# Router logits of the last token tile from rows before their scaling, and one value per slot in the slot table

## The diff under test

The last tile's residual is multiplied by the gain alone, in halves of 512 columns (`last_by_gain`). TensorE turns each half (`last_turn`), ScalarE copies it to a buffer of its own (`last_copy` to `hT4`), and TensorE makes the logits from these rows that are not yet divided by their root (`last_logits`). VectorE multiplies the 36 logits of the tile by the inverse root when it copies them at the head of `route`. The rows themselves are multiplied in place once both halves are turned, and stored from there. The turns ahead of the router read 128 neighbouring columns instead of every eighth one, and the router weights are loaded in the matching order. The slot table's inversion sums one value per slot, twice the token plus the choice; the token is that value shifted right by one.

```diff
@@ load_router
-                sp.dma_start(wr[:, :, 0:4], a["moe_router_group"][l].rearrange("(p c) n -> p c n", c=C)).then_inc(s_wr, 16)
-                sp.dma_start(wr[:, :, 4:36], a["moe_router_expert"][l].rearrange("(p c) n -> p c n", c=C)).then_inc(s_wr, 16)
+                sp.dma_start(wr[:, :, 0:4], a["moe_router_group"][l].rearrange("(c p) n -> p c n", c=C)).then_inc(s_wr, 16)
+                sp.dma_start(wr[:, :, 4:36], a["moe_router_expert"][l].rearrange("(c p) n -> p c n", c=C)).then_inc(s_wr, 16)
@@ GpSimd, ahead of the first gather
-                pool.wait_ge(s_tp, NT * (2 * l + 2))
+                pool.wait_ge(s_tp, (2 * NT - 1) * (l + 1))
+                pool.wait_ge(s_rt4, 2 * (l + 1))
@@ ScalarE
+            def last_copy(l, hf):
+                act.wait_ge(s_rt4, 2 * l + hf + 1)
+                copy(hT4[:, 4 * hf:4 * hf + 4, :], ps[hf][:, :].rearrange("p (c t) -> p c t", c=4)[:, :, 0:TS]).then_inc(s_rc4, 1)
...
                 for j in range(NT):
+                    if n == 3 and j == NT - 1:
+                        last_copy(1, 0)
                     if not ahead:
                         square(n, j, before(j))
                     elif j + 1 < NT:
                         square(n, j + 1, before(j + 1))
-                    if n < 4:
+                    if n == 3 and j == NT - 1:
+                        last_copy(1, 1)
+                    elif n < 4:
                         hT_copy(n, j)
...
             hT_copy(1, 3, 2)
+            last_copy(0, 0)
             square(1, 4, 10)
-            hT_copy(1, 4, 0)
+            last_copy(0, 1)
@@ VectorE, norm_tile
+                if n in (1, 3) and j == NT - 1:
+                    dve.wait_ge(s_gx, n + 1)
+                    dve.wait_ge(s_rt4, n + 1)
+                    dve.tensor_scalar(row(n, j)[0:r, :], row(n, j)[0:r, :], st[0:r, 14 + j:15 + j], None, ALU.mult).then_inc(s_h, 1)
+                    return
...
+            def last_by_gain(n, hf):
+                cols = slice(hf * 512, hf * 512 + 512)
+                if hf == 0:
+                    dve.wait_ge(s_tp, TURNS[n] + 3)
+                    dve.wait_ge(s_hst[0], 16 * (3 * (n // 2) + 2))
+                dve.wait_ge(s_res, (9 + hf, 20 + 5 * hf)[n // 2])
+                dve.tensor_tensor(row(n, 4)[0:TS, cols], x[0:TS, 4, cols], gain[0:TS, cols], ALU.mult).then_inc(s_gx, 1)
...
             tile_add(8)
+            last_by_gain(1, 0)
             tile_add(9)
+            last_by_gain(1, 1)
             norm_tile(1, 4)
@@ VectorE, dense_out
                     dve.tensor_tensor(xs, xs, out_bank(n)[0:r, :], ALU.add).then_inc(s_res, 1)
+                    if n == 2 * NT - 1:
+                        last_by_gain(3, 1)
                     if hf:
                         norm_tile(2 * k + 1, j)
+                    if n == 2 * NT - 2:
+                        last_by_gain(3, 0)
@@ VectorE, route
-                link(dve.tensor_copy(ls, logit_bank[l][:, 0:180].rearrange("p (j n) -> p j n", j=NT)))
+                dve.tensor_copy(ls[:, 0:4, :], logit_bank[l][:, 0:144].rearrange("p (j n) -> p j n", j=4))
+                link(dve.tensor_scalar(ls[:, 4, :], logit_bank[l][:, 144:180], st[:, 18:19], None, ALU.mult))
...
                 for h in range(2):
-                    for k in range(2):
-                        ins = dve.tensor_tensor(sval[:, h, :, :, k], ohh, parts[:, h, :, k:k + 1].to_broadcast([P, 2 * NT, NPB]), ALU.mult)
+                    ins = dve.tensor_tensor(sval[:, h], ohh, parts[:, h].unsqueeze(2).to_broadcast([P, 2 * NT, NPB]), ALU.mult)
                 ins.then_inc(s_slot, 1)
                 dve.wait_ge(s_tab, l + 1)
-                dve.tensor_scalar(tab[:, :, :], ps[5][:, 192:192 + 2 * NPB].rearrange("p (q v) -> p q v", v=2), float(OOB), None,
-                                  ALU.add).then_inc(s_tabc, 1)
+                link(dve.tensor_scalar(tab[:, :, 1], ps[5][:, 192:192 + NPB], float(OOB), None, ALU.add))
+                dve.tensor_scalar(tab[:, :, 0], tab[:, :, 1], 1, None, ALU.logical_shift_right).then_inc(s_tabc, 1)
@@ TensorE
                 for c in range(C):
-                    ins = turn(ps[low + c // 4][:, (c % 4) * P:(c % 4) * P + r], row(n, j)[0:r, c:D:C], r)
+                    src = row(n, j)[0:r, c * P:(c + 1) * P] if n in (1, 3) else row(n, j)[0:r, c:D:C]
+                    ins = turn(ps[low + c // 4][:, (c % 4) * P:(c % 4) * P + r], src, r)
...
+            def last_turn(l, hf):
+                pe.wait_ge(s_gx, 2 * l + hf + 1)
+                if hf == 0:
+                    pe.wait_ge(s_ht, TURNS[2 * l + 1] + 3)
+                for c in range(4):
+                    ins = turn(ps[hf][:, c * P:c * P + TS], row(2 * l + 1, 4)[0:TS, (4 * hf + c) * P:(4 * hf + c + 1) * P], TS)
+                ins.then_inc(s_rt4, 1)
+
+            def last_logits(l, hf):
+                pe.wait_ge(s_rc4, 2 * l + hf + 1)
+                for c in range(4 * hf, 4 * hf + 4):
+                    ins = pe.matmul(logit_bank[l][0:TS, 144:180], hT4[:, c, :], wr[:, c, :], start=(c == 0), stop=(c == C - 1))
+                if hf:
+                    ins.then_inc(s_lg, 1)
+
+            def last_tiles(l):
+                last_turn(l, 0)
+                logits(l, 3)
+                last_turn(l, 1)
+                last_logits(l, 0)
+                last_logits(l, 1)
...
             norm_turn(1, 3, 2)
-            logits(0, 3)
-            norm_turn(1, 4, 0)
-            logits(0, 4)
+            last_tiles(0)
...
-                logits(k, NT - 2)
-                norm_turn(2 * k + 1, NT - 1)
-                logits(k, NT - 1)
+                last_tiles(k)
...
-                        ins = pe.matmul(ps[5][:, 192:192 + 2 * NPB], ohl[0:r, i, :], sval[0:r, h, i].rearrange("p q v -> p (q v)"),
+                        ins = pe.matmul(ps[5][:, 192:192 + NPB], ohl[0:r, i, :], sval[0:r, h, i],
                                         start=(i == 0 and h == 0), stop=(i == 2 * NT - 1 and h == 1))
```

More of the change, by code:

```diff
@@ L56 @@
                   ("iota", P), ("egrp", NE), ("base", NE), ("rcnt", NG * 16),
-                  ("parts", 8 * NT)]:
+                  ("parts", 4 * NT)]:
     CON[_name] = (_at, _at + _w)
@@ L85, in constants @@
     put("rcnt", np.concatenate([1.0 / np.minimum(np.arange(16) + 1, 2 << g) for g in range(NG)]))
-    parts = np.zeros((P, 2, NT, 2, 2), np.float32)
+    parts = np.zeros((P, 2, NT, 2), np.float32)
     for j in range(NT):
         for k in range(2):
-            parts[:, 0, j, k, 0], parts[:, 1, j, k, 0] = T0[j] - OOB, r
-            parts[:, 0, j, k, 1], parts[:, 1, j, k, 1] = 2 * T0[j] - OOB, 2 * r + k
+            parts[:, 0, j, k], parts[:, 1, j, k] = 2 * T0[j] - OOB, 2 * r + k
     put("parts", parts.reshape(P, -1))
@@ L185, in build @@
         hTn = mid[:, 5120:6144].rearrange("p (c t) -> p c t", c=C)
-        junk = mid[:, 6144:7168]
+        junk = mid[:, 6144:6656].bitcast(BF16)
+        hT4 = mid[:, 6656:7168].rearrange("p (c t) -> p c t", c=C)
         ckr = mid[:, 2048:2304]
@@ L246, in build @@
         ohh = rcut(2 * NT * NPB, 2 * NT)
-        sval = rcut(4 * NT * NPB).bitcast(BF16).rearrange("p (h a q v) -> p h a q v", h=2, a=2 * NT, q=NPB)
+        sval = rcut(2 * NT * NPB).bitcast(BF16).rearrange("p (h a q) -> p h a q", h=2, a=2 * NT)
         slh = rcut(2 * 2 * NT).rearrange("p (h a) -> p h a", h=2)
@@ L258, in build @@
         s_eps = sem("eps_set")
+        s_gx, s_rt4, s_rc4 = sem("last_rows_by_gain"), sem("last_rows_turned"), sem("last_rows_copied")
+        TURNS = (0, NT, 2 * NT - 1, 3 * NT - 1)
         s_hi, s_lo, s_hl = sem("weights_high"), sem("weights_low"), sem("hT_low_written")
@@ L529, in link @@
                 pool.wait_ge(s_pc, done[0])
-            pool.memset(st[:, 36:46], 1.0).then_inc(s_eps, 1)
+            pool.memset(st[:, 18:46], 1.0).then_inc(s_eps, 1)
             pool.memset(eps[:, 0:1], 1e-6).then_inc(s_eps, 1)
@@ L642, in _ @@
                     for j in range(NT):
-                        hT_low(j, s_ht, 2 * NT)
+                        hT_low(j, s_ht, TURNS[2])
                     pool.wait_ge(s_lo, 2)
@@ L682, in hT_copy @@
             def hT_copy(n, j, low=None):
-                act.wait_ge(s_tp, NT * n + j + 1)
+                act.wait_ge(s_tp, TURNS[n] + j + 1)
                 if n in (1, 3):
@@ L946, in norm_tile @@
                 inverse_root(r, st[0:r, j:j + 1], st[0:r, 5 + j:6 + j], 1e-6, st[0:r, 14 + j:15 + j])
+                if n in (1, 3) and j == NT - 1:
[3 more added lines that the diff above has]
+                    return
                 if j >= 2 and n < 4:
-                    dve.wait_ge(s_tp, NT * n + j - 1)
+                    dve.wait_ge(s_tp, TURNS[n] + j - 1)
                 if j >= 2 and n in (1, 3):
@@ L1172, in route @@
                                        slh[:, 0].unsqueeze(2).to_broadcast([P, 2 * NT, NPB]), ALU.is_equal))
-                parts = c_("parts", 2).rearrange("p h (a v) -> p h a v", v=2)
+                parts = c_("parts", 2)
```

(27 more changed lines are left out.)

## The program it belongs to

```python
def rmsnorm(x, g):
    y = x * lax.rsqrt(jnp.mean(x * x, axis=-1, keepdims=True) + RMS_EPS)
    return y * g

def hier_moe(h, w_rg, w_re, w_gate, w_up, w_down):      # h = rmsnorm(x, norm_ffn[layer])
    lg = jnp.einsum('nd,dg->ng', xt, w_rg)              # 4 groups
    g_sel = jnp.argmax(lg, axis=-1)
    le = jnp.einsum('nd,de->ne', xt, w_re)              # 32 experts
    ...
    top_v, top_j = lax.top_k(le_g, 2)                   # two experts in the chosen group
    ...
    return routed_experts(...)                          # (silu(x @ w_gate) * (x @ w_up)) @ w_down, gated
```

## Where the time went without the edit

| what | value |
|---|---|
| median of 3 runs | 1137.75 us |
| lowest, highest | 1133.67, 1138.25 us |
| the profiled execution's own time | 1137.98 us |
| its span | 1136.1 us |
| mean granted TensorE clock, of full speed | 0.916 |
| TensorE matmul, busy share of the span | 81% |
| VectorE, ScalarE, GpSimd, busy share | 32%, 24%, 16% |
| HBM read and written over the span | 260 GB/s |
| chain that ended last: TensorE, DMA, VectorE, ScalarE | 58%, 23%, 7%, 4% |

### Its profile

The page is one execution under the profiler, slowest core; times in us unless marked ns, Lnnn a source line. Parts: engine busy times, 40 slices in busy tenths (PEclk is TensorE's granted clock), DMA queues, the critical chain, the costliest instruction groups (busy, mean ns, idle before and its releaser), DMA issues.

```text
span 1136.1 us, 12504 instructions
## 1 busy us (share of the span) xinstructions
PE 925.9 (81%) x4500; PEld 517.2 (46%) x4500; DVE 361.4 (32%) x902; ACT 274.2 (24%) x580; POOL 184.5 (16%) x260
## 2 busy tenths in 40 slices
PE   6999989999929997778756999999569987778750
PEld 4566545455524433233225789978424433233220
DVE  3048994343360110011029164423421110010017
ACT  4132234455402111011024432312211111011012
POOL 0000710000011221110102433330012211110110
PEclk9999998999958999899886999999669999999895
DMA  8210133400378999999976322045669999999926
GB/s 263 89 59 1 59 124 128 169 19 19 145 294 324 370 419 422 421 421 418 420 255 193 107 61 100 25 201 204 250 230 415 375 421 421 421 421 419 387 111 230
DMA packets 65784, 279.19 MB, mean 246 GB/s; under 512 B 14813, under 2 KB 21853, under 8 KB 39242
## 3 DMA queue, kind: packets, MB, share of 16 engines
q1 hardware_dynamic: 55946, 259.68, 58.1%
q0 software_dynamic: 9792, 18.90, 4.5%
HBM read 269.28 MB, written 26.03 MB: 260 GB/s over the span
## 4 chain that ended last, share of the span: by engine, by line
PE 58%; DMA 23%; DVE 7%; ACT 4%; POOL 4%; issue 3%; SPq 1%; POOLq 0%; ACTq 0%; DVEq 0%
DMA ring<-in_moe_w_up 20%; PE bank L1602 16%; PE bank L1336 12%; PE bank L1325 8%; PE bank L1301 5%; PE bank L1707 5%; PE bank L1615 4%; PE bank L1384 3%; PE bank L1448 1%; PE bank L1496 1%; POOL mid L548 1%; DVE mid L951 1%; SPq L365 1%; PE bank L1463 1%; PE bank L1722 1%
## 5 line engine op out<-in xcount | busy, mean ns | idle before, releaser
L1602 PE MATMUL bank<-ring,mid 128*64 128x512 f32 x992 | 249.2, 660 | 57.5 <-DMA ring<-in_moe_w_up 53.6
L1602 PEld LDWEIGHTS bank<-ring,mid 128*64 128x64 f32 x992 | 84.0, 151 | 219.6 <-issue 207.7
L652 ACT ACTIVATE mid<-bank 128x512 f32<-128x512 f32 (+6 forms) x182 | 84.7, 508 | 265.1 <-PE bank L1615 124.1
L1301 PE MATMUL bank<-con,mid 128*128 128x128 f32 (+2 forms) x614 | 97.3, 299 | 48.5 <-DVE mid L951 32.7
L1615 PE MATMUL bank<-ring,mid 128*64 128x512 f32 x496 | 113.3, 597 | 18.6 <-issue 12.9
L1301 PEld LDWEIGHTS bank<-con,mid 128*128 128x128 f32 (+2 forms) x614 | 80.2, 186 | 94.8 <-issue 49.2
L1203 DVE TENSOR_TENSOR mid<-mid,bank 128x256 f32<-128x256 f32 x32 | 13.5, 421 | 312.3 <-ACT mid L849 312.3
L1336 PE MATMUL bank<-dw,hT 128*128 128x402 f32 (+1 forms) x384 | 105.4, 458 | 0.6 <-PE bank L1336 0.6
L849 ACT ACTIVATE mid<-bank 128x256 f32<-128x256 f32 x32 | 12.3, 385 | 287.4 <-PE bank L1602 287.4
L1336 PEld LDWEIGHTS bank<-dw,hT 128*128 128x128 f32 (+1 forms) x384 | 57.6, 177 | 41.4 <-issue 7.2
L1615 PEld LDWEIGHTS bank<-ring,mid 128*64 128x64 f32 x496 | 39.0, 136 | 71.6 <-issue 71.6
(11 more groups left out here) (203 smaller groups left out, 1167.4 us busy)
## 6 DMA issues: line engine op xcount, KB each, us to landing
ring<-in_moe_w_gate SPq DMA_DIRECT2D x62, 1024.0 KB, 12.2
ring<-in_moe_w_up SPq DMA_DIRECT2D x62, 1024.0 KB, 15.6
ring<-in_moe_w_down SPq DMA_DIRECT2D x62, 1024.0 KB, 17.9
dw<-in_gm_w_in SPq DMA_DIRECT2D x4, 2048.0 KB, 19.8
ring<-y_rows SPq DMA_DIRECT2D x8, 1024.0 KB, 7.8
dw<-in_par_w_in SPq DMA_DIRECT2D x4, 1608.0 KB, 9.1
dw<-in_par_w_out SPq DMA_DIRECT2D x2, 2048.0 KB, 8.4
hT<-in_moe_w_down SPq DMA_DIRECT2D x4, 1024.0 KB, 13.5
```

The costliest lines, as they stand in the source:

```text
L652: return act.activation(dst, src, ACT.Copy, scale=scale)
L1301: return pe.transpose(dst, src, ident[0:k, 0:k])
L1602: ins = pe.matmul(ps[2 + b][64 * k:64 * k + 64, :].rearrange("p (w n) -> p w n", w=2), xT[:, b, c, 64 * k:64 * k + 64], w[:, k, :, c, :], ...
```

## A guess before measuring

The prediction took both router stages as bound by a serial chain with no engine full. Gains of 2.7 + 1.35 + 1.1, about 5.2 us, were to reach the end: 1132.4 us, range 1128.5 to 1136.5.

## On the chip

The edit saved 0.52% of the run time.

| | before | changed |
|---|---|---|
| median of 12 runs each | 1138.0 us | 1130.64 us |
| lowest, highest | 1133.67, 1140.72 us | 1126.5, 1134.66 us |
| ratio, 95% interval | 1 | 0.9948 (0.9932 to 0.9964) |
| span of the profiled execution | 1136.1 us | 1128.3 us |

The kernel became faster by 0.52%, 5.9 us by the ratio (4.1 to 7.7); the two medians lie 7.4 us apart. The predicted 1132.4 us lies 1.8 us above the measured median, and the range 1128.5 to 1136.5 holds it.

What follows compares the result with a forecast made beforehand.

Steps and rivals of the forecast that it cites:

- That it would reach the end: Before the gather lands, DMA engines mostly idle (share 0.29) await expert buffers, so an earlier first pair moves the weight stream.
- Layer 0, forecast 2.7 us: Layer 0 router stage: last tile's logits end near 315.5 instead of 318.4; 2.7 us in the sum.
- Layer 1, forecast 1.35 us: Layer 1 router stage: tile 3's logits (3.28 us) now on the chain; 810.6 instead of 812.1, 1.35 us in the sum.
- The slot table, forecast 0.55 us a layer: Slot table: saves half of 1.48 us and adds one operation of about 0.2, so 0.55 us a layer.
- no engine full: Both router stages, 309 to 334 and 801 to 828 us: a serial chain, each later step waiting, no engine full.
- The way to a slower end: Last rows scaled some 1.7 us later in layer 1; store and weight loads hit the gather: about 1144 us; slower 0.07.
- If the clock were kept: Layer 1 router stage: if denser TensorE work kept the clock up, 1.3 us more gain.

## Looking back

### Why the prediction was right

**The cause.** The last tile's logits were at the end of a chain of square, root, inverse root, scaling, turn, copy and matmuls. A division by the root that is put off to the 36 logits lets turn, copy and matmuls begin from rows that need no statistic. From the end of the mixer's last product to the head of the router this saved 3.42 us in layer 0 (9.76 to 6.34) and 1.76 us in layer 1 (11.52 to 9.76). The one value per slot saved 0.73 and 0.74 us from there to the table read, net of 0.12 us that the logits' copy in two pieces costs. Together 6.65 us by the two traces; by the timed runs 5.9 us (4.1 to 7.7), with medians 7.4 us apart.

**It is the chain, not the place of the square.** With the kernel before changed only so that ScalarE squares the last tile ahead of the copy of tile 3, the stage shrank by only 0.31 us in each layer (1135.18 us, ratio 0.9981, 0.9957 to 1.0006), since TensorE was then the next to be waited for: it made tile 3's logits first and then the whole turn of the last tile. Turning the scaled last tile ahead of tile 3's logits as well was not run; an estimate from that run's rows gives 0.6 us more in layer 1 and nothing in layer 0. With the division left where it was, the two orders would so win about 1.2 us of the 5.2 us (3.42 and 1.76) that the stage gained.

**The two parts apart.** With the last tile's part alone the time was 1131.74 us (ratio 0.9943, 0.9919 to 0.9967: 6.5 us, 3.8 to 9.2). With the slot table alone the chain was 0.85 us shorter per layer and the time 1135.5 us (ratio 0.9968, 0.9951 to 0.9985: 3.6 us, 1.7 to 5.6). Both parts win clear of the noise, and the last tile's part is the larger by the chain. The two times do not add up to the whole change: together they would be 10 us, and the whole gave 5.9 us. So what each part is worth is read from the traces' chains and not from these times.

**That it would reach the end.** The prediction read this from a DMA share of 0.29 while the gather is under way: the weight stream is waiting for buffers, so an earlier first pair moves it. In the changed kernel the first gather of layer 0 landed 5.1 us earlier and layer 1 began 4.4 us earlier. A delay of 14.4 us put on the router's chain made the program 14.55 us longer, and the shift of 8.3 us at its first gather of layer 0 (1.4 us of it from ahead of the router) was still 8.8 us when layer 1 began.

**Terms that were mis-sized.** The sum was 5.2 us, and the stages gave 6.65; all three terms were too small. (Taken from the 1137.75 us measured before, 5.2 us gives 1132.55; the forecast was 1132.4.)
- Layer 0, forecast 2.7 us net of the logits' copy, measured 3.30: the prediction took half a turn at 0.6 us and the last matmuls at 1.9 us, both from rows at the half clock. The half turn took 0.39 us and the matmuls 1.58 us on the chain, since the clock fell only at about 312.6 us (mean 0.72 of full speed from 310 to 316 us), behind the half turn and among the matmuls.
- Layer 1, forecast 1.35 us, measured 1.64: the step that tile 3's logits come onto the chain at the lower clock held (3.09 us, with 3.28 forecast).
- The slot table, forecast 0.55 us a layer, measured 0.85 (0.73 and the 0.12 of the logits' copy): the 20 matmuls that invert the map were taken as unchanged, and with 26 instead of 52 columns they fell from 1.17 to 0.82 us.

**A reading that holds in part.** The prediction called no engine full in the router stages. That is so for TensorE, which was busy for 3.12 of the 6 us from 310 to 316 us in the kernel before. The DMA engines were full, with shares of 0.96 to 1.01 from 310 to 328 us, as they loaded weights ahead. The chain of waits does not run over these loads, and the forecast does not change by it.

**The way to a slower end did not come about.** The prediction feared that the last rows, scaled later, would push their store and the weight loads behind it into the gather. They are scaled later, but in layer 1 this ended 8.76 us after the last product instead of 7.63, 1.1 us later where 1.7 were forecast, and the first gathers took as long as before (4.66 and 4.13 us, before 4.56 and 4.14). The scaling itself took 0.75 us instead of 1.29, as it is now one tensor times a value per partition and no longer a product of two tensors; the multiplication by the gain, of two tensors, took 0.68 us for only 64x512. The Trainium skill, VectorE: DVE Perf Modes, section "Mode 2×_2P — use both read ports for one tensor", states that a float32 operation with a single tensor in SBUF can take two elements a cycle where one with two tensors takes one; the 0.75 against 1.29 us for 64x1024, a factor of 1.7, fits that.

**If the clock were kept.** The prediction priced this at 1.3 us in layer 1. In the run with the last tile's part alone it happened: the stage took 7.76 us instead of the 9.76 of the whole change, with the granted clock at full speed until 7.4 us after the last product. Tile 3's logits gave 1.1 of these 2.0 us (3.09 to 1.98); the half turn and the last matmuls gave the other 0.9 (0.62 and 1.86 to 0.39 and 1.22). TensorE's work in this stage was the same in both, so the runs do not show that denser work keeps the clock up.

### What to carry to other kernels

Where a row's normalization stands ahead of a small product, the scale per row can be applied to the product: the wide steps then need no statistic, and the statistic runs beside them. Before such a chain is priced, put each engine's own work in its program order; reordering ScalarE, the engine that seemed to hold the chain up, won only 0.31 us a layer here, because TensorE was busy with other logits. Price short TensorE steps at the clock that the stage will have once it is shorter, and give the price at either clock.

### What the hardware showed that was not expected

In layer 1 the granted clock fell between 4.6 and 5.0 us after the mixer's last product (at full speed before, at half behind) in five of the six traces of this case. In the sixth, the changed kernel with the slot table of before, it fell 7.4 us after it, although TensorE's program in this stage was that of the changed kernel. In the changed kernel it fell at 800.8 us, while TensorE ran matmuls of 36 columns (busy for 0.84 of that microsecond). The later fall was worth 2.0 us of the stage (7.76 against 9.76 us). The Trainium skill, TensorE: Matmul & The Clock Gate, section "What's actually happening", says of the rise of the clock that it varies from run to run with a phase of its own; in these traces the fall varied too, from 4.6 to 7.4 us after the last product. What set it in the sixth trace was not tried.

The twenty matmuls of the slot table (16 over 128 rows, 4 over 64), at half speed, went from 1.17 to 0.82 us when their columns went from 52 to 26, from 58 to 41 ns each: even at so few columns, halving them was worth 17 ns a matmul.
